# Two-layer hybrid mixer: the short convolution reads its PSUM bank, the second layer's gate matmuls move into the projection slots, and one row leads the output projection

### Which function is being tuned?

```python
def short_conv(x, w, b):                       # CONV_WIDTH = 4, CONV_LEFT = 2
    xp = jnp.pad(x, ((0, 0), (2, 1), (0, 0)))
    y = b
    for k in range(4):
        y = y + xp[:, k:k + n] * w[k]
    return y

def rglru_coeffs(xc, w_r, b_r, w_i, b_i, lam): # 8 heads x 64
    r = jax.nn.sigmoid(einsum("bnhd,hde->bnhe", xh, w_r) + b_r)
    i = jax.nn.sigmoid(einsum("bnhd,hde->bnhe", xh, w_i) + b_i)
    log_a = -8.0 * r * jax.nn.softplus(-lam)
    return jnp.exp(log_a), jnp.sqrt(-jnp.expm1(2.0 * log_a)) * (i * xc)

def linear_scan(a, b, h0, reverse):            # h_t = a_t h_{t-1} + b_t
    ...

# mixer of a layer; p = z @ w_in_mix has four parts of 512: xl, gl, u, v
xc = short_conv(xl, conv_w, conv_b)
h_f, h_b = forward and backward scans over xc  # latent scans start from the context's last state
y_lru = (h_f + h_b) * gelu(gl)
y_sgu = u * (w_s @ layernorm(v) + b_s)         # per chunk of 128 tokens, 4 groups
h = h + gate * (concat([y_lru, y_sgu]) @ w_out_mix)
# in the last layer the context needs only xl and its scans
```

### Which lines change?

- Convolution (both layers): the padded copy `xpad`, its ScalarE copies and the GpSimd memsets go. VectorE's three taps read the PSUM bank of `xl` and write the columns that each tap reaches. Banks are free only when the convolution is done, so slot 4 waits for the third convolution in the first layer and for the second one in the second layer.
- Second layer: the gate matmuls of units 0 to 4 and 7 stand inside a slot (after block 5 of slot 3, after the first block of slots 4 to 7, after block 5 of slot 11), those of 5 and 6 still behind slots 8 and 9. ScalarE takes units 0 to 4 in steps 2 to 6 and 5 to 7 in steps 9 to 11 (before: 3 to 6, then 8 to 11). Unit 4 has four tiles of its own (`fifth`), so it waits for no scan, and the first roots are taken after unit 4, not unit 3. VectorE does the statistics of `v` and the coefficients of unit 4 ahead of the first scan.
- Second layer's output projection: row 0 does its first three blocks, then row 1 its three, then row 0 the next four, then row 1. VectorE makes the three low halves of `y` ahead of the low half of row 1's weights.

```diff
+GATES_AT = 5
+GATES_INSIDE = {3: 0, 4: 1, 5: 2, 6: 3, 7: 4, 11: 7}
+GATES_BEHIND = {8: 5, 9: 6}
...
-        xpad = sb("xpad", [P, 2, 2, SEQ + 3])
+        sb("before_xc", [P, 4, SEQ + 3])
         xc = sb("xc", [P, LT, T])
-        sb("y_alone_rest", [P, 16, P])
+        fifth = sb("fifth", [P, 4, T])
...
+        def unit_tiles(l, u):
+
+            if l == DEPTH - 1 and u == 4:
+                return tuple(fifth[:, i, :] for i in range(4))
+            return tuple(tile[:, u % 4, :] for tile in (l_q, l_bx, l_a, l_s))
...
+                def gates_of(u):
+
+                    t_, d_ = u // 2, u % 2
+                    pe.wait_ge(xc_ready, 4 * l + t_ + 1)
+                    if u == 0:
+                        pe.wait_ge(mix_in, 32 * (l + 1))
+                        pe.wait_ge(bd_in, 64 * (l + 1))
+                    if u == 1 and sets == 2:
+                        pe.wait_ge(xc_ready, 4 * l + 3)
+                    if u >= sets:
+                        pe.wait_ge(ti_ready, 8 * l + u - sets + 1)
+                    pe.wait_ge(swapped[t_], 32 * (l + 1))
+                    for kind_, dst in enumerate(gate_banks(l, u)):
+                        for a in range(2):
+                            rows = head_rows(a ^ kind_)
+                            m = pe.matmul(dst[head_rows(a), :], bd[rows, kind_ * 8 + d_ * 4 + t_, :], (xc, xc_swapped)[kind_][rows, t_, :],
+                                          start=True, stop=True, tile_position=(HEAD * (a ^ kind_), HEAD * a), skip_group_check=True)
+                    m.then_inc(gate_mm, 1)
+
                 pe.wait_ge(hid_ready, HID0 + KF * (2 * l + 1))
                 first_slots(n, at["slot"], x_bank[0:SIDE])
+                inside, behind = (GATES_INSIDE, GATES_BEHIND) if l == DEPTH - 1 else ({}, {GATE_LAG + u: u for u in range(8)})
                 for q in range(SIDE, IN_SLOTS):
                     pe.wait_ge(lo_ready, at["slot"] + q + 1)
                     kind, t = q // 4, q % 4
                     if q == 4:
-                        pe.wait_ge(copy_ready, 8 * l + 3)
-                    if kind == 2:
-                        pe.wait_ge(copy_ready, 8 * l + t + 3)
+                        pe.wait_ge(xc_ready, 4 * l + (3 if l < DEPTH - 1 else 2))
+                    if q == 9:
+                        pe.wait_ge(xc_ready, 4 * l + 4)
+                    if q in (10, 11):
+                        pe.wait_ge(copy_ready, 4 * l + t - 1)
                     if q == 12:
                         pe.wait_ge(vn_ready, l + 1)
                     if kind == 1:
...
+                            if kk == 0 and q in inside:
+                                gates_of(inside[q])
...
+                            if k == GATES_AT and q in inside:
+                                gates_of(inside[q])
                     m.then_inc(slot_done, 1)
-                    if GATE_LAG <= q < GATE_LAG + 8:
-
-                        u = q - GATE_LAG
-                        t_, d_ = u // 2, u % 2
-                        pe.wait_ge(xc_ready, 4 * l + t_ + 1)
-                        if u == 0:
-                            pe.wait_ge(mix_in, 32 * (l + 1))
-                            pe.wait_ge(bd_in, 64 * (l + 1))
-                        if u == 1 and sets == 2:
-                            pe.wait_ge(copy_ready, 8 * l + 3)
-                        if u >= sets:
-                            pe.wait_ge(ti_ready, 8 * l + u - sets + 1)
-                        pe.wait_ge(swapped[t_], 32 * (l + 1))
-                        for kind_, dst in enumerate(gate_banks(l, u)):
-                            for a in range(2):
-                                rows = head_rows(a ^ kind_)
-                                m = pe.matmul(dst[head_rows(a), :], bd[rows, kind_ * 8 + d_ * 4 + t_, :], (xc, xc_swapped)[kind_][rows, t_, :],
-                                              start=True, stop=True, tile_position=(HEAD * (a ^ kind_), HEAD * a), skip_group_check=True)
-                        m.then_inc(gate_mm, 1)
+                    if q in behind:
+                        gates_of(behind[q])
...
                 def first_rows():
 
-                    for k in order[:-1]:
-                        pe.wait_ge(y_lo_ready, y_count(l, k))
+                    for some in (order[:3], order[3:-1]):
                         for d in range(2):
-                            if k == order[0]:
+                            if some[0] == order[0]:
                                 pe.wait_ge(lo_ready, at["slot"] + 1 + d)
-                            block(d, k)
+                            for k in some:
+                                if d == 0:
+                                    pe.wait_ge(y_lo_ready, y_count(l, k))
+                                block(d, k)
                     for d in range(2, 6):
...
+                last = l == DEPTH - 1
+                units = {u + 2: u for u in range(5)} | {u + 4: u for u in range(5, 8)} if last else {u + GATE_LAG: u for u in range(8)}
...
                     if kind == 0:
                         c = C_CONV + l * 5 * LT + t
                         act.activation(xc[:, t, :], x_bank[t][:], ACT.Identity, bias=par[:, c + 4 * LT:c + 4 * LT + 1],
-                                       scale=par[:, c + 2 * LT:c + 2 * LT + 1])
-                        if t >= 2:
-                            act.wait_ge(xc_ready, 4 * l + t - 1)
-                        act.activation(xpad[:, t % 2, :, 2:2 + SEQ], x_bank[t].rearrange("p (s n) -> p s n", s=2),
-                                       ACT.Copy).then_inc(copy_ready, 1)
+                                       scale=par[:, c + 2 * LT:c + 2 * LT + 1]).then_inc(tap_ready, 1)
                     if kind == 2:
                         act.activation(gl[:, t, 0:wl], po[t % 2][:, 0:wl], ACT.Copy).then_inc(copy_ready, 1)
...
-                    late = GATE_LAG + (l == DEPTH - 1)
-                    for u in [u_ for u_ in range(8) if q == u_ + (GATE_LAG if u_ < 4 else late)]:
+                    for u in (units[q],) if q in units else ():
                         t_, d_ = u // 2, u % 2
                         c = l * 8 + d_ * 4 + t_
-                        r = u % 4
+                        u_q, u_bx, u_a, u_s = unit_tiles(l, u)
                         g_r, g_i = gate_banks(l, u)
                         act.wait_ge(gate_mm, 8 * l + u + 1)
-                        if u >= 4:
+                        if u == 0:
+                            act.wait_ge(lam_ready, 3)
+                        elif u >= 4 + last:
                             act.wait_ge(scan_ready, 4 * l + t_ - 1)
-                        elif u == 0:
-                            act.wait_ge(lam_ready, 3)
-                        act.activation(l_q[:, r, :], g_r[:], ACT.Tanh, bias=half_b[:, 0, c:c + 1], scale=0.5).then_inc(act_chain, 1)
-                        act.activation(l_bx[:, r, :], g_i[:], ACT.Tanh, bias=half_b[:, 1, c:c + 1], scale=0.5).then_inc(ti_ready, 1)
+                        act.activation(u_q, g_r[:], ACT.Tanh, bias=half_b[:, 0, c:c + 1], scale=0.5).then_inc(act_chain, 1)
+                        act.activation(u_bx, g_i[:], ACT.Tanh, bias=half_b[:, 1, c:c + 1], scale=0.5).then_inc(ti_ready, 1)
                         act.wait_ge(act_chain, 2 * (8 * l + u) + 1)
 
-                        act.activation(l_a[:, r, :], l_q[:, r, :], ACT.Exp, bias=lam_t[:, 5, c:c + 1],
+                        act.activation(u_a, u_q, ACT.Exp, bias=lam_t[:, 5, c:c + 1],
                                        scale=lam_t[:, 5, c:c + 1]).then_inc(exp_ready, 1)
-                        act.activation(l_s[:, r, :], l_q[:, r, :], ACT.Tanh, bias=lam_t[:, 4, c:c + 1],
+                        act.activation(u_s, u_q, ACT.Tanh, bias=lam_t[:, 4, c:c + 1],
                                        scale=lam_t[:, 4, c:c + 1]).then_inc(act_chain, 1)
-                        if u % 4 == 3:
-
-                            for u_ in range(u - 3, u + 1):
+                        if u in ((4, 7) if last else (3, 7)):
+
+                            for u_ in range(u // 5 * 4, u // 5 * 4 + 4):
+                                root_of = unit_tiles(l, u_)[3]
                                 act.wait_ge(act_chain, 2 * (8 * l + u_) + 2)
-                                act.activation(l_s[:, u_ % 4, :], l_s[:, u_ % 4, :], ACT.Sqrt).then_inc(sqrt_ready, 1)
+                                act.activation(root_of, root_of, ACT.Sqrt).then_inc(sqrt_ready, 1)
...
             def conv(l, t):
 
-                dve.wait_ge(copy_ready, 8 * l + t + 1)
-                if t == 0:
-                    dve.wait_ge(pad_zero, l + 1)
+                dve.wait_ge(tap_ready, 4 * l + t + 1)
                 o = xc[:, t, :].rearrange("p (s n) -> p s n", s=2)
+                x = x_bank[t].rearrange("p (s n) -> p s n", s=2)
                 c = C_CONV + l * 5 * LT + t
                 for k in (0, 1, 3):
```

(54 more changed lines are left out.)

1 line of the change is left out of this document (removed).

### What does the profiler show before the change?

One profiled execution on the slowest core, in us unless ns is written; L12 is line 12 of the kernel. 1 busy time (PEld: TensorE's weight loads), 2 busy tenths in 40 slices (PEclk: granted clock), 3 DMA queues, 4 the chain that ended last, 5 costly groups with the idle time before them and its releaser, 6 DMA issues.

```text
span 1554.3 us, 22125 instructions
## 1 busy us (share of the span) xinstructions
PE 1532.4 (99%) x8822; PEld 1312.5 (84%) x8822; DVE 1047.9 (67%) x1294; ACT 679.2 (44%) x1105; POOL 157.5 (10%) x188
## 2 busy tenths in 40 slices
PE   8999999999999999999999999999999999999997
PEld 6888888888878888888888898888888896999997
DVE  5777874784868577874378577875358769975553
ACT  4434433333684343433233352433333359664453
POOL 0011110022000201101002200011002211000011
PEclk9999999999999999999999999999999999999999
DMA  9577764674422257663367437664257525455562
GB/s 370 203 210 202 208 186 130 210 211 130 140 82 69 95 176 211 198 187 102 114 202 220 128 124 215 204 211 122 95 189 225 168 91 157 150 190 197 191 205 94
DMA packets 77228, 264.64 MB, mean 170 GB/s; under 512 B 9424, under 2 KB 9680, under 8 KB 76112
## 3 DMA queue, kind: packets, MB, share of 16 engines
q1 hardware_dynamic: 69456, 250.80, 49.1%
q0 software_dynamic: 7680, 12.59, 5.1%
HBM read 247.62 MB, written 1.05 MB: 160 GB/s over the span
## 4 chain that ended last, share of the span: by engine, by line
PE 95%; ACT 1%; DVE 1%; DMA 1%; issue 0%; SPq 0%; POOL 0%; DVEq 0%
PE bank L484 86%; PE bank L612 2%; PE bank L606 2%; PE bank L608 2%; DMA ada_head<-head_w 1%; PE bank L747 1%; PE bank L772 1%; PE bank L749 1%; PE bank L748 1%; PE bank L561 0%; ACT w_hi L901 0%; PE bank L783 0%; PE bank L500 0%; PE bank L537 0%; DVE w_lo L1198 0%
## 5 line engine op out<-in xcount | busy, mean ns | idle before, releaser
L901 ACT ACTIVATE w_hi<-raw 128x1024 fp32r<-128x1024 f32 x317 | 336.1, 1060 | 714.0 <-PE bank L484 697.1
L1198 DVE TENSOR_TENSOR w_lo<-raw,w_hi 128x1024 fp32r<-128x1024 f32 x317 | 389.5, 1230 | 311.1 <-ACT w_hi L901 310.7
L484 PE MATMUL bank<-z_hi,w_hi 128*128 128x512 f32 (+2 forms) x1480 | 534.4, 361 | 2.2 <-DVE w_lo L1198 1.8
L484 PE MATMUL bank<-z_lo,w_hi 128*128 128x512 f32 (+2 forms) x1480 | 531.8, 359 | 0.0
L484 PE MATMUL bank<-z_hi,w_lo 128*128 128x512 f32 (+2 forms) x1480 | 531.7, 359 | 0.0
L484 PEld LDWEIGHTS bank<-z_hi,w_hi 128*128 128x128 f32 x1480 | 277.8, 188 | 52.7 <-issue 5.7
L484 PEld LDWEIGHTS bank<-z_hi,w_lo 128*128 128x128 f32 x1480 | 277.9, 188 | 42.6
L484 PEld LDWEIGHTS bank<-z_lo,w_hi 128*128 128x128 f32 x1480 | 277.9, 188 | 41.4
L484 PE MATMUL bank<-h_hi,w_hi 128*128 128x512 f32 (+1 forms) x770 | 265.4, 345 | 0.0
L484 PE MATMUL bank<-h_lo,w_hi 128*128 128x512 f32 (+1 forms) x770 | 264.9, 344 | 0.0
L484 PE MATMUL bank<-h_hi,w_lo 128*128 128x512 f32 (+1 forms) x770 | 264.8, 344 | 0.0
(11 more groups left out here) (177 smaller groups left out, 1376.7 us busy)
## 6 DMA issues: line engine op xcount, KB each, us to landing
raw<-weights SPq DMA_DIRECT2D x320, 512.0 KB, 4.2
ada_raw<-ada_w SPq DMA_DIRECT2D x128, 512.0 KB, 4.2
ada_head<-head_w SPq DMA_DIRECT2D x8, 1024.0 KB, 18.4
up_acc<-up_acc POOLq DMA_DIRECT2D x20, 256.0 KB, 6.6
down_acc<-down_acc POOLq DMA_DIRECT2D x12, 256.0 KB, 6.2
up_acc<-up_acc POOLq DMA_DIRECT2D x40, 64.0 KB, 5.6
res<-x_t SPq DMA_DIRECT2D x4, 512.0 KB, 5.1
xc_swapped<-xc SPq DMA_DIRECT2D x16, 128.0 KB, 2.4
```

Of the source, the lines that this page charges most:

```text
L484: m = pe.matmul(bank[:, to], w, x[:, k, at], start=start and i == 0, stop=stop and i == 2, skip_group_check=True)
L901: act.activation(w_hi[:, r, weights_at(s)], raw[:, r, :], ACT.Copy).then_inc(hi_ready, 1)
L1198: dve.tensor_tensor(w_lo[:, r, weights_at(s)], raw[:, r, :], w_hi[:, r, weights_at(s)].bitcast(F32), ALU.subtract).then_inc(lo_ready, 1)
```

### What were the times without the change?

| what | value |
|---|---|
| time, median of 3 runs | 1557.17 us (1557.15 to 1559.31) |
| the profiled execution's own time | 1556.19 us |
| its span, granted TensorE clock | 1554.3 us, 0.998 |
| TensorE matmul busy | 1532.4 us (99%) |
| VectorE busy | 1047.9 us (67%) |
| ScalarE busy | 679.2 us (44%) |
| GpSimd busy | 157.5 us (10%) |
| DMA, mean over the span | 170 GB/s |
| chain that ended last | TensorE 95% of the span |
| second layer's mixer, 1280 to 1300 us | TensorE 20.00, VectorE 18.79, ScalarE 19.42 us busy of 20 |
| the same, 1300 to 1320 us | TensorE 17.49, VectorE 18.33, ScalarE 18.87 us busy of 20 |
| the same, 1320 to 1345 us | TensorE 23.06, VectorE 23.66, ScalarE 18.79 us busy of 25 |

### What was expected?

The prediction took TensorE to bound the kernel, busy 1532.4 of 1554.3 us. Its terms summed as 1557.2 - 1.7 (second layer) + 0.5 (first layer) = 1556.0 us, range 1553.6 to 1558.2 us.

### Faster or slower?

The kernel needs nearly the same time, 0.35% more.

The kernel after takes 1562.57 us (median of 7 runs, 1561.59 to 1563.53), the kernel before 1556.71 us in the same comparison (7 runs). The ratio is 1.0035, 95% interval 1.0026 to 1.0045: slower by 5.9 us of the medians, and outside the range that was given. The profiled spans are 1559.8 and 1554.3 us, 5.5 us apart.

The account below looks back on a forecast made before the run.

Parts of the forecast that it names:

- 1.7 us gained in the second layer: Second layer: a gain of 1.2 to 2 us, estimated 1.7, with some 1 us put back for the output projection.
- TensorE bounds, and only its waits can be won: Whole kernel: TensorE busy 1532.4 of 1554.3 us; only its idle waits can be won, 4.5 us in the second layer's mixer.
- The waits before units 6 and 7 (2.5 us) go: Second layer, TensorE: with unit 4 ahead of the scan, the 2.5 us before these units' gate matmuls should go.
- The first scan ends 3 us later: Second layer, VectorE: unit 4's coefficients and the statistics go first, so this scan ends some 3 us later than 1306.4 us.
- ScalarE's chain ends 2 us earlier: Second layer, ScalarE: table load and units 5 to 7 start at the scan's end; the chain ends about 2 us earlier, not 3.3.
- The first layer loses 0.5 us: First layer: slot 4 must wait for the third convolution, about 0.5 us, with VectorE's work there ending at 414.62 us.
- About 1 us given back in the output rows: Second layer's output projection: row 1 waits for its weights' low half, row 0 comes early to blocks 6 and 7; some 1 us.
- The prediction's strongest case for a loss: Both layers: late scan leaves no slack, PSUM reads slow taps, some 2 us more each, 1561 us; slower by over 0.2%: 0.05.

### Why was the prediction wrong?

It forecast 1556.0 us, less than 0.1% from the kernel before, with 1.7 us gained in the second layer and 0.5 lost in the first. Measured were 1562.57 us against 1556.71, slower by 0.35%.

**Main cause.** In the second layer the change lets ScalarE take the first units of the recurrent block one step earlier, with unit 4 among them, and behind them it loads the square root's table (1.28 us) and takes four roots (2.19 us). The high half of the next weight slot stands behind all that. VectorE has the low half of this slot in front of the statistics of `v`, unit 4's coefficients and the first scan, so it stood idle for 4.94 us, and the scan began at 1312.0 instead of 1301.8 us. ScalarE's unit 5 waits for the scan, TensorE's gate matmuls of unit 7 wait for unit 5, and TensorE was idle for 4.36 us. In the kernel before this high half stood behind the roots too, but VectorE's scan stood ahead of the low half, so nothing waited. With nothing changed but this one high half, made ahead of table load and roots, the kernel took 1558.77 us, 3.8 less, two thirds of the loss. The kernel before, timed beside it, took 1557.21 us; the ratio was 0.9999 (0.9986 to 1.0012), the medians are 1.6 us apart. With unit 4 put back behind the scan the idle time and the loss remained (1561.84 us), and the same move of the high half then again won 3.5 us (1558.33). The Trainium skill, PSUM — Partial Sum Buffer, section "Engine vs sequencer instructions", says that the queues of ScalarE and VectorE are strictly first in, first out. The trace agrees: VectorE idled 4.94 us although the first roots that its scan needs were being written from 1304.68 us on.

**TensorE bounds, and only its waits can be won: right as to the bound.** It stayed busy for 1535.5 of 1559.8 us. But 3.1 of the 5.5 us between the two profiles are more busy time, which fits the matmuls at the lower clock behind the long wait; only 2.4 us are more idle time.

**The waits before units 6 and 7 (2.5 us) go: half right.** Unit 6's wait of 1.15 us went, since unit 4 no longer waits for the scan. Unit 7's wait grew from 1.36 to 4.36 us, since unit 5 still does.

**The first scan ends 3 us later: the step that failed.** It ended 10.2 us later. The prediction charged the scan with the work that VectorE now does ahead of it (statistics 1.5, coefficients 1.4 us) and with nothing else. It left out three things. The roots that the scan reads come later, behind 2.7 us of unit 4: even with the scan put first it began at 1305.85 instead of 1301.81 us (0.4 us of it is that this trace runs late). The low half of the slot now stands ahead of the scan too, 1.1 us, so VectorE's work there is 4.1 and not 3 us. And this low half waits for its high half, which ScalarE makes behind unit 4 and 3.5 us of table load and roots: VectorE's work began at 1307.96 us only, after 4.94 us of idle time. Putting the scan ahead of that low half, with the high half still late, didn't help (1562.64 us): the statistics were then late, and the normalization of `v`, which ScalarE does ahead of unit 5, waited 5.09 us for them.

**ScalarE's chain ends 2 us earlier: wrong by its start.** It ended 4.8 us later (1326.7 against 1321.9). From its table load to the last tanh that the spatial matmuls need it takes about 10 us (1316.60 to 1326.7). Its length was not the error: it started at 1316.60 us and not near 1309.

**The first layer loses 0.5 us: right by the trace.** Slot 4 waited 0.67 us for the third convolution. With the convolution's part alone on the kernel before the same wait appeared and no other new one, and the time was 1557.92 against 1557.21 us, a difference within the noise.

**About 1 us given back in the output rows: right by the trace.** From the spatial matmuls to row 4 TensorE took 22.9 us, 0.9 more than before; four waits of 1.86 us together stand where one of 1.17 was. With the old order of rows put back the trace of its single execution has one wait of 1.88 us, and row 4 came 0.4 us earlier, so the new order explains about half.

**The prediction's strongest case for a loss** was a pushed back scan that leaves no slack, together with slow PSUM reads, 2 us in each layer, 1561 us. The first half is what happened, but with 5 us in the second layer alone; the taps were no slower from PSUM (2.31 us for three, 2.33 from SBUF). That its 1561 us lies near the measured time is chance: it had the wrong layer for half of the loss.

**The low clock is not a cause.** Behind the wait of 4.36 us the granted clock fell to the lower level, 0.50 from 1320 to 1324 us. With the wait filled by throwaway matmuls it stayed at 1.00 and the kernel took 1562.40 us, because 2.55 us of new waits stood in the slow matmuls' place. It is a consequence of the long wait and set no time of its own. The Trainium skill, TensorE: Matmul & The Clock Gate, section "What's actually happening", has a gate with two levels, 1.2 and 2.4 GHz; the window with nothing but 0.50 and those with 1.00 agree.

**What stays open.** With the high half ahead of the roots the kernel was still 1.6 us of medians above the kernel before, and with unit 4 put back as well 1.8 us. The 0.7 us of the first layer and the 0.4 us of the rows are read from traces and are near the noise of the times. The gate matmuls inside the slots hand each slot over about 1.2 us later, by two traces; what they cost in the kernel after was not run by itself.

### What carries over to other kernels?

When work moves to an earlier place on an engine that serves several consumers, list everything that now stands behind it, and look which of that is the front of another engine's queue: here a weight slot's high half of 1 us behind 3.5 us of table load and roots cost the whole kernel 3.8 us. A late producer is followed through every engine's order before a size is put on it; a busy time of 18 in 20 us says that there is little slack, not where the wait will stand. And a low clock beside a wait is tested before it is priced, since the next wait may be hidden under the slow matmuls.

### What was not expected of the hardware?

Three taps of the convolution took VectorE 2.31 us when they read the PSUM bank (128x508 to 128x510) and 2.33 us when they read SBUF (128x512), both in f32 with the other operand in SBUF. The Trainium skill, VectorE: DVE Perf Modes, section "Rules for kernel authors", offers two ways for work on a matmul's output: accept the plain rate from PSUM, or copy to SBUF first if many operations follow. For three f32 taps the trace shows no gain from the copy.

A change of ScalarE's function set cost 1.3 us between functions in all these traces: the load started at 1303.39 us and the first root at 1304.68. The Trainium skill, ScalarE: Activation LUTs, section "What ACT_TABLE_LOAD costs", measures 1283 ns for the load, which agrees (1.28 us), and adds 1380 ns of drain, which no row here shows; the measurement decides.

The granted clock fell not only behind 4.36 us without a matmul. In the kernel with unit 4 put back and the high half ahead of the roots, waits of 1.39 and, 11 us later, 2.20 us were followed by 0.58 in one window of 4 us; in the kernel after with only the high half moved, waits of 0.85, 0.89 and 1.63 us were followed by 1.00 throughout.
